# The first loads of a four-layer trunk put in the order of their use

## What was changed

The order in which GpSimd issues the first loads changes: the value weights and chunk pair 0 come first, then the small fills of constants, the pooling weights, pair 1, the column parameters, pairs 2 to 5, the mask and the spatial parameters, and pairs 6 and 7. The sizes of the transfers stay the same. SyncE still issues input tiles 0 to 3 at once; tile 4 now waits until pair 1 has landed, tile 5 for pair 2, tile 6 for pair 3, tile 7 for pair 5 and tile 8 for pair 7, and each later tile for the tile two before it. In the first three groups of the first layer, the transposes of the next four input tiles move from behind gb 1, gb 2, u 0 and u 1 to behind gb 2, u 0, u 1 and u 2, and their evictions on ScalarE move with them. The casts on VectorE stay where they were.

```diff
@@ tensor program
-                        if first and j > 0:
-                            transposes(4 * n + 3 + j)
+                        if first and j == 2:
+                            transposes(4 * n + 4)
...
                     for j in range(3):
                         chunk(l, n, "u", j, m_u, a_u, triple(l, n, j) + 1)
-                        if first and j < 2:
-                            transposes(4 * n + 6 + j)
+                        if first:
+                            transposes(4 * n + 5 + j)
                         spatial(l, n, j)
@@ scalar program
-                        if first and j > 0:
-                            evict(4 * n + 3 + j)
+                        if first and j == 2:
+                            evict(4 * n + 4)
...
                         gate_gelu(l, n, j)
-                        if first and j < 2:
-                            evict(4 * n + 6 + j)
+                        if first:
+                            evict(4 * n + 5 + j)
@@ gpsimd program
+            value_weights(0)
+            loads_to(1)
             e.memset(CEPS[:], EPS).then_inc(g_init, 1)
             e.memset(CNH[:], -0.5).then_inc(g_init, 1)
             e.memset(ONE[:], 1.0).then_inc(g_init, 1)
             for p in range(2):
                 e.memset(WPBD[p][:], 0.0).then_inc(g_init, 1)
+            e.wait_ge(g_init, 5)
+            pool_weights(0)
+            loads_to(2)
             column_params(0)
-            value_weights(0)
-            loads_to(8)
+            loads_to(6)
             e.dma_start(out=maskT[:], in_=c_maskT_d).then_inc(d_mask, 16)
             spatial_params(0)
-            e.wait_ge(g_init, 5)
-            pool_weights(0)
+            loads_to(8)
@@ sync program
+            def input_tile(i):
+                e.dma_start(out=X[:, i, :], in_=x_d[i * 128:(i + 1) * 128, :]).then_inc(d_x[i], 16)
+
             e.dma_start(out=VB[0][:, 0:128], in_=c_ident_d).then_inc(d_id, 16)
-            for i in range(NT):
-                e.dma_start(out=X[:, i, :], in_=x_d[i * 128:(i + 1) * 128, :]).then_inc(d_x[i], 16)
-                if i == 3:
-                    e.dma_start(out=PINV[:], in_=c_pinv_d).then_inc(d_const, 16)
-                    e.dma_start(out=PINVW[:], in_=c_pinvw_d).then_inc(d_const, 16)
-                    e.dma_start(out=FLAG[:], in_=c_flag_d).then_inc(d_const, 16)
+            for i in range(4):
+                input_tile(i)
+            e.dma_start(out=PINV[:], in_=c_pinv_d).then_inc(d_const, 16)
+            e.dma_start(out=PINVW[:], in_=c_pinvw_d).then_inc(d_const, 16)
+            e.dma_start(out=FLAG[:], in_=c_flag_d).then_inc(d_const, 16)
+            for i in range(4, NT):
+
+                pos = (1, 2, 3, 5)[i - 4] if i < 8 else 7
+                if i <= 8:
+                    e.wait_ge(d_w[slot(0, pos)], loaded(0, pos))
+                if i > 8:
+                    e.wait_ge(d_x[i - 2], 16)
+                input_tile(i)
             norm_params(0, 0)
```

## What the kernel has to compute

```python
D_MODEL, BATCH, SEQ, DEPTH = 1024, 8, 2048, 4
D_FF = 2816
# CONV_WIDTH 384, POOL_WIDTH 256, SGU_WIDTH 384, CHUNK 128

def reference(x, w_in, w_conv, w_pool, pool_scale, sgu_ln_g, w_spatial, b_spatial,
              w_o, ln1_g, ln1_b, w_gate_up, w_down, ln2_g, ln2_b):
    c0 = CONV_WIDTH
    for l in range(DEPTH):
        proj = x @ w_in[l]                                  # (B, S, IN_WIDTH)
        xa = proj[..., 0:c0]
        gb = proj[..., c0:2 * c0]
        gc = proj[..., 2 * c0:3 * c0]
        p = proj[..., 3 * c0:3 * c0 + POOL_WIDTH]
        uv = proj[..., 3 * c0 + POOL_WIDTH:]
        ya = short_gated_conv(xa, gb, gc, w_conv[l])         # (B, S, CONV_WIDTH)
        yb = multiscale_pool(p, w_pool[l], pool_scale[l])    # (B, S, POOL_WIDTH)
        yc = chunked_sgu(uv, sgu_ln_g[l], w_spatial[l], b_spatial[l])  # (B, S, SGU_WIDTH)
        mix = jnp.concatenate([ya, yb, yc], axis=-1) @ w_o[l]
        h = layer_norm(ALPHA * x + mix, ln1_g[l], ln1_b[l])
        x = layer_norm(ALPHA * h + swiglu(h, w_gate_up[l], w_down[l]), ln2_g[l], ln2_b[l])
    return x
```

## The kernel as it stood

| | before |
|---|---|
| time, median of 3 runs | 2589.35 us |
| lowest and highest run | 2589.05 and 2605.05 us |
| span of the profiled execution, slowest core (7) | 2587.3 us |
| spans of the eight cores | 2576.8 to 2587.3 us |
| PE busy | 2472.5 us (96%) |
| DVE busy | 2055.1 us (79%) |
| ACT busy | 1075.6 us (42%) |
| POOL busy | 723.8 us (28%) |

### Profiler output for the unedited kernel

One profiled execution on the slowest core, in us unless ns is written; L12 is line 12 of the kernel. 1 busy time (PEld: TensorE's weight loads), 2 busy tenths in 40 slices (PEclk: granted clock), 3 DMA queues, 4 the chain that ended last, 5 costly groups with the idle time before them and its releaser, 6 DMA issues.

```text
span 2587.3 us, 42589 instructions; the slowest of 8 cores (2576.8 to 2587.3 us)
## 1 busy us (share of the span) xinstructions
PE 2472.5 (96%) x12512; PEld 1151.6 (45%) x12512; DVE 2055.1 (79%) x3593; ACT 1075.6 (42%) x1728; POOL 723.8 (28%) x1054
## 2 busy tenths in 40 slices
PE   3899999999999999999999999999999999999998
PEld 1444444444444444444444444444444444444443
DVE  2688878878787887787878888778788888777887
ACT  1445434334443543343444453434344454343323
POOL 4241222212343231221234323222124422132221
PEclk7999999999999999999999999999999999999999
DMA  9012637536313164452730334636352034274562
GB/s 220 16 19 40 106 64 118 82 58 106 55 41 58 25 112 78 75 100 41 124 59 17 58 59 82 106 52 119 60 93 42 17 58 85 47 131 80 100 131 82
DMA packets 56191, 195.20 MB, mean 75 GB/s; under 512 B 8464, under 2 KB 8592, under 8 KB 55968
## 3 DMA queue, kind: packets, MB, share of 16 engines
q0 software_dynamic: 48480, 167.24, 38.5%
q1 hardware_dynamic: 7488, 25.25, 3.2%
HBM read 348.83 MB, written 8.39 MB: 138 GB/s over the span
## 4 chain that ended last, share of the span: by engine, by line
PE 79%; DVE 8%; issue 6%; DMA 3%; another core or an unknown queue 1%; POOL 1%; ACT 1%; DVEq 0%; POOLq 0%; ACTq 0%
PE P L317 36%; PE P L361 23%; PE P L275 9%; PE P L312 7%; PE P L251 2%; PE P L265 2%; DMA W<-w_gu_t 2%; DVE SM L600 1%; PE P L295 1%; DMA VW<-w_v 1%; DVE SM L605 1%; DVE X L690 1%; DVE TR L632 1%; DMA W<-w_o_t 0%
## 5 line engine op out<-in xcount | busy, mean ns | idle before, releaser
L361 PE MATMUL P<-W,BIG 128*128 128x512 bf16 x2816 | 617.1, 379 | 0.0
L361 PEld LDWEIGHTS P<-W,BIG 128*128 128x128 bf16 x2816 | 273.8, 98 | 322.6
L275 PE MATMUL P<-XT,W 128*128 128x512 bf16 x1792 | 408.9, 382 | 7.2 <-DVE BIG L662 7.2
L690 DVE SCALAR_TENSOR_TENSOR X<-X,P 128x512 f32<-128x512 f32 x384 | 258.4, 685 | 148.4 <-PE P L361 122.7
L317 PE MATMUL P<-XT,VW 128*128 128x512 bf16 x1408 | 333.0, 380 | 13.6 <-DVE W L753 13.6
L317 PE MATMUL P<-XT,W 128*128 128x512 bf16 x1408 | 333.8, 380 | 8.4 <-DVE ER L774 7.6
L317 PE MATMUL P<-TR,W 128*128 128x512 bf16 x1408 | 332.6, 379 | 1.9 <-DVE VR L759 1.9
L479 ACT ACTIVATE SQ<-X,MV 128x1024 bf16<-128x1024 f32 x128 | 147.2, 1150 | 302.1 <-DVE MV L698 302.1
L275 PEld LDWEIGHTS P<-XT,W 128*128 128x128 bf16 x1792 | 172.0, 98 | 212.4 <-issue 20.3
L312 PE MATMUL P<-W,BIG 128*128 128x512 bf16 x1024 | 227.3, 379 | 0.9 <-DMA W<-w_o_t 0.7
L497 ACT ACTIVATE VR<-P 128x512 f32<-128x512 f32 x176 | 105.0, 597 | 288.2 <-PE P L317 288.2
(11 more groups left out here) (90 smaller groups left out, 3364.6 us busy)
## 6 DMA issues: line engine op xcount, KB each, us to landing
W<-w_gu_t POOLq DMA_DIRECT2D x176, 512.0 KB, 11.7
W<-w_dn_t POOLq DMA_DIRECT2D x88, 512.0 KB, 5.7
W<-w_chunks POOLq DMA_DIRECT2D x28, 512.0 KB, 9.9
X<-x SPq DMA_DIRECT2D x16, 512.0 KB, 35.4
W<-w_o_t POOLq DMA_DIRECT2D x16, 512.0 KB, 9.3
out<-X SPq DMA_DIRECT2D x16, 512.0 KB, 2.7
GBUF<-ln_g SPq DMA_DIRECT2D x8, 512.0 KB, 5.7
BBUF<-ln_b SPq DMA_DIRECT2D x8, 512.0 KB, 8.4
```

The source lines that it names most:

```text
L275: r = e.matmul(o[:], lhsT=w[:, half, k, :], rhs=XT[:, k, n * 512:(n + 1) * 512], start=(k == 0), stop=(k == 7))
L361: r = e.matmul(o[:], lhsT=ACT_[:, k, i * 128:(i + 1) * 128], rhs=ws[k // 2][:, k % 2, nh * 512:(nh + 1) * 512], start=(k == 0), stop=(k == ...
L690: e.scalar_tensor_tensor(out=xs, in0=xs, scalar=alpha, in1=PS[where[("o", k)]][:], op0=ALU.mult, op1=ALU.add, accum_out=None if kn is None ...
```

## Timing with the edit

Change in run time: -1.4%.

| | before | after |
|---|---|---|
| time, median of 4 runs | 2589.64 us | 2554.53 us |
| lowest and highest run | 2589.05 and 2605.05 us | 2554.18 and 2556.95 us |
| span of the profiled execution, slowest core | 2587.3 us | 2552.8 us |
| spans of the eight cores | 2576.8 to 2587.3 us | 2540.5 to 2552.8 us |

The ratio of the times is 0.9862, with a 95% interval of 0.9846 to 0.9879: the change makes the kernel 35 us faster. In some executions the cores of one die ran at a lower clock and took longer, and all ratios leave these out. The intervals of three of the experiments are still wider than the effects in question, so the causes are read from the traces, mostly by one landmark, the start of the first value tile of the fourth token group. Up to there, nearly all that the change touches has happened.

A forecast was written before the change was run, and what follows sets the result against it. The prediction took TensorE's 32.1 us DMA stop in the first token group as the bound: 32 + 1 + 1.5 + 3.5 less 2.5 gives net 35.5, all on the path; 2589.4 - 35.5 = 2554 us, range 2548 to 2564.

The forecast's parts named there:

- The main mechanism: First token group: TensorE's 32.1 us wait for the pooling weights, issued last at the start, goes with the new load order.
- The stop goes, worth 32 us, and no load is late in its place: First pool matmul of the first token group: its wait for pooling weights vanishes, 32 us, with other loads early enough.
- 3 to 8 us of slack at each chunk pair: First token group: weight chunks land 3 to 8 us a step before TensorE, starting at 17, wants the pairs.
- The value weights come 1 us earlier: Start of the first token group: earlier value weights gain 1 us.
- The step that failed: Start of loading: four input tiles and the value weights come first, 12 us with start-up; then chunks at 18 and 21.
- the prediction's own prices per byte: Starting DMA queues: 34.2 us for 5.68 MB, 31.4 us for 9.52 MB; about 3.2 us a weight chunk, 1.7 an input tile.
- The low clock around the stop costs 1.5 us: First token group: matmuls run at the low clock before and after the stop; its going gains 1.5 us.
- The later transposes bring 3.5 us: First three groups: one place later hides most of 7.3 us cast waits, part returns at the next bank; gain 3.5 us.
- New short waits cost 2.5 us: TensorE: short new waits for chunks or pool inputs take back 2.5 us of the gain.
- The strongest rival, that the stop only moves to other late loads: Transfers land out of order or held tiles late; stop moves to last chunk or spatial weights: near 2583 us; within 1%: 0.11.

## Afterwards

### Why the prediction was right in its total and wrong in two of its terms

The main cause of the gain is that TensorE no longer stands still for 32 us in the first token group. Before, the first pool matmul waited 32.1 us on the slowest core (31.4 us in the mean of the eight) for 32 KB of pooling weights, the last loads in the weight queue; after the change no matmul of the four groups waits for a DMA on any core. With the new order of the loads and the held back input tiles 4 to 15 alone, the transposes in their old place, the fourth token group starts 26.6 us earlier than before, of the 37.6 us of the whole change. The other 11.0 us come from the transposes: moved alone on the kernel before they bring 10.7 us, and put back alone in the changed kernel they cost 11.0 us (10.0 and 10.4 us without what differs ahead of the first group, which they can't touch).

Predicted were 2554 us, and 2554.5 us were measured. The main mechanism was right. That the total was hit to 1 us is luck: two terms of the sum were off, on opposite sides, and a cost in the first group was not in it.

- **The stop goes, worth 32 us, and no load is late in its place: right.** The prediction found 3 to 8 us of slack at each chunk pair. The trace after shows no wait for one. TensorE also starts 3.2 us later than before, which gives the pairs more time, but with the value weights issued later it starts at 18.7 us and still waits for no pair. The slack hangs on the held back tiles: with all input tiles asked for at once, TensorE waits 5.8 us on core 0 for the last chunk pair of the first group, and the fourth group starts 8.9 us later.
- **The value weights come 1 us earlier: wrong.** The first value tile starts 3.2 us later (21.8 for 18.6 us, mean of the cores). Before, this tile waited for the value weights (0.5 us on core 0, 1.6 us on core 7), and the prediction took them for what sets the start. The step that failed is the one that let input tiles 0 to 3 and the value weights land first, within 12 us with the start-up, and the pairs after them. At the prediction's own prices per byte the tiles (4 times 1.7 us) and the value weights (0.79 MB, 4.7 us) come to 11.6 us without any start-up. And chunk pair 0 stands right behind the value weights while the input tiles share the engines with both: on core 0 of the changed kernel the four tiles are cast 4.2 to 5.0 us apart, and the fourth, which stands on TensorE ahead of the first value tile, only at 19.7 us, where it was 15.1 us. With the value weights and pair 0 issued 2.6 and 2.4 us later, the start is back at 18.7 us. The Trainium skill, in "DMA: Bandwidth & Descriptors", section "Queues, rings and completion order", says that each DMA engine takes turns between the queues that have work; the 4.2 to 5.0 us from cast to cast, for tiles priced at 1.7 us each, fit that.
- **The low clock around the stop costs 1.5 us: about right.** On core 0, the 24 matmuls behind the first pool matmul took 7.75 us before, at a granted clock of 0.50 up to 70 us, and take 5.34 us after; so 2.4 us, all of it behind the stop. The value tiles ahead of it are slow in both kernels: their 32 matmuls take 7.83 us before and 7.43 us after, where a later group's take 5.37 us.

```profile
65.41 7.75 PE L275 MATMUL P<-XT,W 128*128 128x512 bf16 x24
...
38.29 5.34 PE L275 MATMUL P<-XT,W 128*128 128x512 bf16 x24
```

- **The later transposes bring 3.5 us: wrong by a factor of three.** They bring 10.7 to 11.0 us. The prediction read 7.3 us of waits for the casts in the trace, then took half off, as VectorE was thought to be loaded so far that the wait would return at the next bank. It did not return: the changed kernel's transposes wait 0.0 us. The reading of 7.3 us was also low as a price, because the first group, with the long stop in it, had only 0.48 us of these waits: with the new loads and the old transposes it has 3.10 us, and all three groups 9.8 us. The later place adds 1.4 us of short waits for VectorE in them on core 0, which leaves 8.4 us of idle time. The remaining 2 to 2.6 us go with matmuls and transposes that ran slower behind the waits, in some of the groups (below).
- **New short waits cost 2.5 us: about right.** In the first three groups, the waits for VectorE before pool, spatial and chunk matmuls are 3.3 us on core 0 and 4.1 us on core 4, where they were 1.2 us on both; so 2.1 to 2.9 us are new. Some 1.1 us of that come with the later transposes, which bring 0.6 us in each of the second and third groups when they are moved alone.

So the loads were forecast at 32 us (32 and 1 and 1.5, less 2.5) and brought 26.6 us, the transposes at 3.5 us and brought 11.0 us; together 35.5 us were forecast and 37.6 us arrived at the fourth group. The 26.6 us can be added up, as an estimate: 31.4 us for the stop and 2.4 us for the clock behind it (core 0), less 3.8 us by which the first group starts later with the old transposes, less the 2.6 us of waits for casts that appear in the first group once the stop no longer covers them, less some 0.7 us of other short waits, make 26.7 us. The prediction had no term for the 2.6 us.

The strongest rival, that the stop only moves to other late loads, was alive. With the pooling loads alone moved to the front of the kernel before, a wait of 9.0 us for the spatial weights and 2.8 us for chunk pairs appeared, and the fourth group started only 18.0 us earlier. Neither was the last place in the queue the whole of the stop: with the pooling loads put back last in the changed kernel it is 14.1 us on core 0, where it was 31.1 us. It ends 12.4 us sooner and begins 4.6 us later. The stop came from that place in a queue that shared the engines with twelve input tiles which nobody wanted yet.

Of the loads' 26.6 us, moving the pooling loads is worth 18.0 us and holding the tiles back 8.9 us. That leaves nothing for the rest of the new order. Without the holding back the fourth group starts at 136.0 us, with the old transposes that would be about 147 us (an estimate, 11.0 us added), and the kernel before with the pooling loads alone moved has 146.7 us. What the rest gains at the chunk pairs and the spatial weights it loses at the start of the first group, 22.5 us for 18.3 us. No run holds the tiles back with the old order, so what that alone is worth is not shown.

What stays open: from 37.6 us at the fourth group, 36.3 us reach the end in the mean of the eight spans, and 34.5 us in the slowest one. In the changed kernel core 4 waits 16.8 us for summed weights (L753) over the whole run and core 0 only 10.1 us, and the core that is slowest differs from run to run. What makes one core lose these microseconds is not shown.

### What to carry to other kernels

Before adding bandwidth or buffers at a kernel's start, list for each first load the time at which it lands and the time at which it is first used, and issue in that order; a load of 32 KB at the end of a queue landed only after everything ahead of it, and that took longer for what the other queue moved meanwhile. Holding back what is not wanted soon deserves attention too: here it was worth 8.9 us, against 18.0 us for the load moved forward. But loads moved ahead can delay the other queue's first transfers, here by 3 us, so ask which of the two TensorE needs first. A wait of TensorE for another engine's small step, here a cast, can be removed by moving its use one place later in TensorE's program; here that brought 10.7 us for 7.3 us of idle time read. Don't write part of such a wait off unless a row shows where it would return, and look for waits that a longer stop covers and that appear when it goes.

### What was not expected of the hardware

Even a short wait of TensorE can be followed by a lower clock, and the same wait is not always. Windows of the kernel before, core 0 (us, busy of TensorE, its weight loads, VectorE, ScalarE and GpSimd, then the granted clock, DMA share and GB/s), around a wait of 2.91 us for a cast in the second group, which ends at 110.9 us, and around the one of 2.92 us at the same place of the third group, which ends at 149.9 us:

```profile
104.00:108.00 4.00, 4.00 (x19) 1.62 (x17) 3.29 (x5) 0.97 (x2) 2.12 (x5) 1.00 0.00 0
108.00:112.00 4.00, 1.09 (x11) 0.83 (x11) 3.44 (x6) 2.06 (x5) 0.39 (x2) 0.90 0.00 0
112.00:116.00 4.00, 4.00 (x14) 1.51 (x13) 1.87 (x3) 2.16 (x4) 0.46 (x1) 0.67 0.00 0
116.00:120.00 4.00, 4.00 (x27) 2.05 (x25) 3.06 (x5) 1.75 (x2) 0.20 (x1) 1.00 0.00 0
...
146.00:150.00 4.00, 1.08 (x8) 0.39 (x7) 2.98 (x5) 1.78 (x3) 0.39 (x2) 1.00 0.01 2
150.00:154.00 4.00, 4.00 (x26) 2.00 (x25) 2.81 (x5) 2.70 (x4) 0.66 (x2) 1.00 0.00 0
```

TensorE is busy all through 112 to 116 us, but the granted clock there is 0.67, a mix of the lower level of 1.2 GHz and full speed, and the 24 chunk matmuls behind the transposes take 6.91 us. After the equal wait in the third group the clock stays at 1.00 and the same 24 take 5.34 us. On the eight cores of the kernel before, the second and third groups have the same waits for casts, 3.4 us each; six of these sixteen groups last 37.3 us and ten 38.5 to 39.0 us. So the wait cost 1.3 to 1.7 us beyond its length in ten groups and next to nothing in the other six; what decides it, these runs don't show. In the changed kernel, which has no such waits, the granted clock is 1.00 throughout the second and third groups on all eight cores; here core 0:

```profile
90.00:129.00 39.00, 38.01 (x241) 19.59 (x240) 31.51 (x57) 18.30 (x30) 14.60 (x24) 1.00 0.01 1
```
